# A routed expert FFN: the down projection with its two operands swapped

**Profile.** How to read it: one execution, slowest core, us unless ns; L and a number is a source line. 1 busy time by engine, 2 the same in 40 slices (tenths; PEclk the granted TensorE clock), 3 DMA queues, 4 the chain that set the end, 5 groups by cost and what they waited for, 6 DMA issues and landing times.

```text
span 1727.0 us, 36565 instructions
## 1 busy us (share of the span) xinstructions
PE 1639.9 (95%) x13990; PEld 1628.7 (94%) x13990; DVE 606.2 (35%) x1802; ACT 288.2 (17%) x692; POOL 296.6 (17%) x553
## 2 busy tenths in 40 slices
PE   7959999999999999999999999999999999999980
PEld 6849999999999999999999999999999999999980
DVE  4652333332333333323333333333333333333326
ACT  2511111111111111111111111111111111111112
POOL 1221111111111111111111110111111111111114
PEclk9969999999999999999999999999999999999995
DMA  9468877778888778888898888888888988888815
GB/s 362 186 222 274 272 257 254 268 283 274 286 291 282 269 265 284 297 294 300 281 306 280 290 289 272 286 296 310 284 302 289 304 289 293 293 283 286 286 25 202
DMA packets 230063, 473.35 MB, mean 274 GB/s; under 512 B 12993, under 2 KB 17689, under 8 KB 230039
## 3 DMA queue, kind: packets, MB, share of 16 engines
q1 hardware_dynamic: 214007, 430.72, 69.4%
q0 software_dynamic: 16032, 42.28, 11.2%
HBM read 438.30 MB, written 34.66 MB: 274 GB/s over the span
## 4 chain that ended last, share of the span: by engine, by line
PE 93%; DVE 2%; DMA 1%; ACT 1%; POOL 1%; issue 1%; SPq 0%; POOLq 0%; DVEq 0%
PE pair L535 57%; PE pair L550 28%; PE pair L509 2%; PE pair L519 2%; PE pair L419 1%; PE pair L492 1%; DVE fin L935 1%; PE pair L394 1%; PE pair L440 1%; DMA scale_b<-mix_scale 1%; ACT fin L604 1%; PE pair L522 0%; POOL x_t L959 0%; PE pair L503 0%; PE pair L430 0%
## 5 line engine op out<-in xcount | busy, mean ns | idle before, releaser
L535 PE MATMUL pair<-x_cols,raw 128*128 128x128 f32 (+3 forms) x8192 | 1005.2, 284 | 1.0 <-ACT x_cols L646 1.0
L535 PEld LDWEIGHTS pair<-x_cols,raw 128*128 128x128 f32 x8192 | 993.5, 196 | 1.4 <-ACT x_cols L646 1.4
L550 PE MATMUL pair<-act,raw 128*128 128x128 f32 (+3 forms) x4096 | 495.9, 280 | 0.0
L550 PEld LDWEIGHTS pair<-act,raw 128*128 128x128 f32 x4096 | 486.4, 190 | 0.0
L895 DVE TENSOR_SCALAR inner<-pair,bias_cur 128x154 f32<-128x154 f32 x256 | 96.9, 378 | 620.5 <-PE pair L535 620.5
L1022 POOL DMA_INDIRECT sum_rows<-y_rows,idx_cur x66 | 112.4, 1702 | 1043.9 <-issue 1013.0
L677 ACT ACTIVATE sig<-inner 128x154 f32<-128x154 f32 x256 | 85.1, 332 | 975.1 <-DVE inner L895 975.1
L914 DVE TENSOR_SCALAR y_cols<-pair,bias_cur 128x128 f32<-128x128 f32 x256 | 88.6, 346 | 396.9 <-PE pair L550 396.9
L655 ACT ACTIVATE y_rows<-pair,gate_cur 128x512 f32<-128x512 f32 x65 | 44.1, 678 | 344.6 <-PE pair L519 340.2
L896 DVE TENSOR_SCALAR inner<-pair,bias_cur 128x154 f32<-128x154 f32 x256 | 94.4, 369 | 0.0
L904 DVE TENSOR_TENSOR act<-up_gate,sig 128x154 f32<-128x154 f32 x256 | 81.7, 319 | 23.3
(11 more groups left out here) (129 smaller groups left out, 564.5 us busy)
## 6 DMA issues: line engine op xcount, KB each, us to landing
raw<-w_gu SPq DMA_DIRECT2D x128, 2048.0 KB, 8.4
raw<-w_dn SPq DMA_DIRECT2D x64, 2048.0 KB, 7.7
x_t<-x SPq DMA_DIRECT2D x8, 512.0 KB, 6.1
x_rows<-x_t SPq DMA_DIRECT2D x8, 512.0 KB, 3.1
sum_rows<-y_rows SPq DMA_DIRECT2D x8, 512.0 KB, 3.1
fin<-sum_rows SPq DMA_DIRECT2D x8, 512.0 KB, 6.5
out<-fin SPq DMA_DIRECT2D x8, 512.0 KB, 2.6
gb<-ln SPq DMA_DIRECT2D x4, 512.0 KB, 12.0
```

Source lines behind the costliest of these rows:

```text
L535: last = pe.matmul(ub[r][:, t * SLOTS:t * SLOTS + width], w[:, k, t], x_cols[:, k, 0:width], start=t == 0 and k == 0, stop=k == KD - 1, sk ...
L550: last = pe.matmul(ub[u % RING][:, t * SLOTS:t * SLOTS + width], w[:, k, t], act[:, k, 0:width], start=n == 0, stop=k == KD - 1, skip_grou ...
```

**Starting point.**

- time, median of 3: 1726.43 us (1726.21 to 1726.48)
- the profiled execution: 1728.79 us, span 1727.0 us
- TensorE busy, matmul / weight load: 95% / 94% of the span
- VectorE, ScalarE, GpSimd busy: 35%, 17%, 17%
- share of the ending chain on TensorE: 93%
- gate and up matmuls (L535): 8192 records, 1005.2 us
- down matmuls (L550): 4096 records, 495.9 us
- mean granted TensorE clock: 0.977 of full speed
- HBM traffic: 274 GB/s over the span

**Reference program.**

```python
def expert_ffn(xb, w_gu, b_gu, w_dn, b_dn):          # (R, 1024) rows of one expert
    h = xb @ w_gu + b_gu                             # w_gu (1024, 2048)
    g = jnp.minimum(h[..., 0::2], 7.0)
    up = jnp.clip(h[..., 1::2], -7.0, 7.0)
    glu = g * jax.nn.sigmoid(1.702 * g)
    return ((up + 1.0) * glu) @ w_dn + b_dn          # w_dn (1024, 1024)

logits = x2d @ router_w + router_b
top_vals, top_idx = lax.top_k(logits, 4)
gates = jax.nn.softmax(top_vals, axis=-1)
# y[t, k] = expert_ffn of token t by its k-th expert
out = jnp.einsum("tk,tkd->td", gates, y)
x = layer_norm(DEEPNORM_ALPHA * x + out, ffn_ln_g, ffn_ln_b)
```

**Change tried.** The down projection swaps its operands. A 128x128 block of activations (features by tokens) is stationary and 512 columns of the weights stream, so that the result has tokens on the partitions; 16 products replace 64 for the 128 main slots. The transposes back and the bias on VectorE go. The bias enters as a product instead: `select` is a one-hot choice of the expert's row, and `bias_rows` holds all experts' biases as a high and a low part in F32R; GpSimd prepares both. The tail slots, now 32, are computed in jobs wider than 128 by products with 32 stationary columns and 256 moving ones, each quarter of the output into its own group of 32 partitions (`down_tail`). The widest loop has 160 columns instead of 154. The two loads of down weights are issued when the job before has ended its down projection, and the next job's rows are transposed between the second and the third step of the down projection, into banks of the gate and up ring.

```diff
-SLOTS = 154
+SLOTS = 160
 TAIL = SLOTS - P
-            def down(j, u, width):
-                pe.wait_ge(s_raw[u // 2], j * 16 + 16)
-                pe.wait_ge(s_out_of, out_of(j, u - RING))
-                w = unit_of_raw(raw, u)
-                order = [(t, k) for t in range(2) for k in range(KD)]
...
-                    last = pe.matmul(ub[u % RING][:, t * SLOTS:t * SLOTS + width], w[:, k, t], act[:, k, 0:width],
-                                     start=n == 0, stop=k == KD - 1, skip_group_check=True)
-                last.then_inc(s_tile, 1)
+            def down(j, n, width):
+                h, k0 = down_unit(n)
+                pe.wait_ge(s_raw[GU // 2 + h], j * 16 + 16)
+                pe.wait_ge(s_act, j * GU + k0 + 4)
+                if n == 0:
+                    pe.wait_ge(s_yrow, rows_out(j))
+                    pe.wait_ge(s_select, j + 1)
+                if k0 == 0:
+                    pe.matmul(tb[h], select[:, :], bias_rows[:, h * 512:(h + 1) * 512], start=True, stop=False)
+                for k in range(k0, k0 + 4):
+                    end = k == KD - 1
+                    last = pe.matmul(tb[h], act[:, k, 0:P], raw[:, GU // 2 + h, k], start=False, stop=end)
+                last.then_inc(s_down, 2 if n == DN - 1 and width == P else 1)
+
+            def down_tail(j):
+                pe.wait_ge(s_xcol, j * 3 + 4)
+                apart(pe)
+                for c in range(QUARTERS):
+                    pe.matmul(tail_bank[c * TAIL:(c + 1) * TAIL, 0:QW], select[:, 0:TAIL].bitcast(F32),
+                              bias_rows[:, c * QW:(c + 1) * QW].bitcast(F32), start=True, stop=False)
+                for k in range(KD):
+                    for c in range(QUARTERS):
+                        last = pe.matmul(tail_bank[c * TAIL:(c + 1) * TAIL, 0:QW], act[:, k, P:SLOTS],
+                                         raw[:, GU // 2 + c // 2, k, c % 2 * QW:(c % 2 + 1) * QW],
+                                         start=False, stop=k == KD - 1)
+                last.then_inc(s_down, 1)
...
-                for u in range(UNITS):
-                    (gate_up if u < GU else down)(j, u, width)
-                    if u == 0:
-                        turn_y(j - 1, DN - 1)
+                for u in range(GU):
+                    gate_up(j, u, width)
                     if u == 2:
                         dispatch(j + 1)
-                    if u == GU - 1:
+                for n in range(DN):
+                    down(j, n, width)
+                    if n == 1:
+                        pe.wait_ge(s_out_of, out_of(j, GU - 1))
                         turn_x(j + 1)
-                    if u > GU:
-                        turn_y(j, u - GU - 1)
+                if width > P:
+                    down_tail(j)
...
                 for q in range(LOADS):
-                    sp.wait_ge(s_tile, unit_n(j - 1, 2 * q + 1))
+                    if q < GU // 2:
+                        sp.wait_ge(s_tile, unit_n(j - 1, 2 * q + 1))
+                    else:
+                        sp.wait_ge(s_down, down_n(j - 1, DN))
```

More of the change, by code:

```diff
@@ L65 @@
 DN = 4
-UNITS = GU + DN
+DN_STEPS = DN + 1
 COLS = 256
-LOADS = UNITS // 2
+LOADS = 6
 RAWS = LOADS
@@ L76 @@
     0, P, 2 * P + QP, 2 * P + QP + 2, 2 * P + QP + 4, 2 * P + QP + 6)
-K_END = K_BOFF + MORE + 2
+K_SEL = K_BOFF + MORE + 2
+K_END = K_SEL + EXPERTS
 C_BAND, C_FIRST, C_TRI = 0, GROUPS * P, 2 * GROUPS * P
@@ L91, in pool_n, with build_program @@
     return job * POOL_STEPS + n
-def build_program(nc, x, w_mix, mix_scale, ln1, ln2, router_w, router_b, w_gu, w_dn, biases, keep, consts,
-                  halo, out):
+def build_program(nc, x, w_mix, mix_scale, ln1, ln2, router_w, router_b, w_gu, w_dn, biases, b_dn, keep,
+                  consts, halo, out):
     x1_rows = nc.dram_tensor("x1_rows", [SEQ + SLOTS, D], F32).ap()
@@ L117, in build_program @@
         act = sb("act", [P, KD, SLOTS])
+        bias_rows = sb("bias_rows", [2 * EXPERTS, D], F32R)
+        select = sb("select", [2 * EXPERTS, P], F32R)
         inner = sb("inner", [P, 2, 2, SLOTS])
@@ L120, in build_program @@
         up_gate = sb("up_gate", [P, 2, SLOTS])
-        y_cols = sb("y_cols", [P, 2, 2, P])
-        y_tail = sb("y_tail", [P, 2, DN, TAIL])
         y_rows = sb("y_rows", [P, 2, D])
@@ L132, in build_program @@
         gate_cur = sb("gate_cur", [P, 2])
-        bias_next = sb("bias_next", [P, 3 * KD])
-        bias_cur = sb("bias_cur", [P, 3 * KD])
+        bias_next = sb("bias_next", [P, 2 * KD])
+        bias_cur = sb("bias_cur", [P, 2 * KD])
         rank = sb("rank", [P, NT, EXPERTS])
@@ L139, in build_program @@
         ident = kc[:, K_IDENT:K_IDENT + P]
+        b_raw = sb("b_raw", [2 * EXPERTS, D])
         cc = sb("cc", [P, C_END])
@@ L231, in build_program @@
         s_out_of = sem("s_out_of")
+        s_down = sem("s_down")
+        s_b_raw, s_b_rows, s_select = sem("s_b_raw"), sem("s_b_rows"), sem("s_select")
         s_in = sem("s_in")
@@ L235, in build_program @@
         s_act = sem("s_act")
-        s_ytr = sem("s_ytr")
         s_yrow = sem("s_yrow")
@@ L264, in unit_n, with down_n @@
         def unit_n(j, u):
-            return j * UNITS + u + 1
+            return j * GU + u + 1
         def out_of(j, u):
-            return j * UNITS + RING + u + 1
+            return j * GU + RING + u + 1
+        def down_n(j, step):
+            return j * DN_STEPS + DN_STEPS + step + 1
         def added(j):
             return j * 16 + 32
-        def y_turned(j, i):
-            return j * 4 + i + 2
         def rows_out(j):
@@ L293, in turned, with gate_up_weights, down_unit @@
                 return tail_bank[:, 0:2 * QP].rearrange("p (h q s) -> p h q s", h=2, q=QUARTERS)
[L294 to L301, removed]
+            return ub[piece + 1].rearrange("p (k s) -> p k s", k=4)
+        def gate_up_weights(u):
+            return raw[:, u // 2, :, u % 2 * COLS:(u % 2 + 1) * COLS].rearrange("p k (n t) -> p k t n", t=2)
+        def down_unit(n):
+            return n % 2, n // 2 * 4
         @block.sync
@@ L334, in _ @@
             sp.dma_start(x1_rows[SEQ + P:SEQ + SLOTS, :], zeros[0:TAIL]).then_inc(s_own, 16)
+            for i in range(2):
+                sp.dma_start(b_raw[i * EXPERTS:(i + 1) * EXPERTS, :], b_dn).then_inc(s_b_raw, 16)
             load_weights(0, 0)
@@ L361, in _ @@
                     if q == 2:
-                        sp.wait_ge(s_bcur, j * 3)
+                        sp.wait_ge(s_bcur, j * 2)
                         apart(sp)
                         sp.dma_start(bias_next[:, :], biases[e]).then_inc(s_bias, 16)
-            sp.wait_ge(s_bcur, jobs * 3)
+            sp.wait_ge(s_bcur, jobs * 2)
             apart(sp)
@@ L371, in _ @@
                 apart(sp)
-            sp.wait_ge(s_tile, jobs * UNITS)
+            sp.wait_ge(s_tile, jobs * GU)
+            apart(sp)
+            sp.wait_ge(s_down, down_n(jobs - 1, DN))
             apart(sp)
@@ L469, in _ @@
                     logits(i - 2)
-            pe.wait_ge(s_zero, 6)
+            pe.wait_ge(s_zero, 4)
             pe.wait_ge(s_mask, 1)
@@ L499, in turn_x @@
                     pe.wait_ge(s, job * 16 + 16)
-                if not isinstance(job, int):
-                    pe.wait_ge(s_yrow, rows_out(job - 1))
                 for h in range(2):
-                    last = pe.transpose(tail_bank[:, h * QP:(h + 1) * QP], x_rows[0:QP, 1, h * P:(h + 1) * P],
-                                        ident[0:QP, 0:QP])
+                    last = pe.transpose(tail_bank[:, h * QP:(h + 1) * QP], x_rows[0:QP, 1, h * P:(h + 1) * P], ident)
                 last.then_inc(s_xtr, 1)
@@ L508, in turn_x @@
                         k = 4 * piece + c
-                        last = pe.transpose(tb[piece][:, c * P:(c + 1) * P], x_rows[:, 0, k * P:(k + 1) * P], ident)
+                        last = pe.transpose(ub[piece + 2][:, c * P:(c + 1) * P], x_rows[:, 0, k * P:(k + 1) * P], ident)
                     last.then_inc(s_xtr, 1)
[L512 to L524, removed]
             def gate_up(j, u, width):
@@ L529, in gate_up @@
                 pe.wait_ge(s_out_of, out_of(j, u - RING))
-                w = unit_of_raw(raw, u)
+                w = gate_up_weights(u)
                 for t in range(2):
@@ L563, in _ @@
             pe.wait_ge(s_tab, 2)
+            pe.wait_ge(s_b_rows, 1)
             turn_x(0)
@@ L585, in _ @@
                     run_job(j, width)
-            turn_y(jobs - 1, DN - 1)
         @block.scalar
@@ L648, in y_out @@
             def y_out(j, half):
-                ac.wait_ge(s_ytr, y_turned(j, 2 * half + 1))
+                ac.wait_ge(s_down, down_n(j, 2 + half))
                 if half == 0:
@@ L657, in y_out @@
                 if half == 1:
+                    ac.wait_ge(s_down, down_n(j, DN))
                     ac.activation(y_rows[0:QP, 1, 0:QW], tail_bank[0:QP, 0:QW], ACT.Copy,
@@ L661, in gate_up_bias @@
             def gate_up_bias(job):
```

(60 more changed lines are left out.)

**After the run.** The kernel now needs 3.3% more time.

The kernel after takes 1784.43 us (1782.69 to 1786.01, four runs) against 1726.45 us before in the same comparison: a ratio of 1.0334 with a 95% interval of 1.0316 to 1.0352, that is 3.3% or 58 us slower. The profiled execution has a span of 1783.2 us, 56.2 us more than before, at the same mean granted clock of 0.977.

A forecast was written before the change was run, and what follows sets the result against it. The prediction took TensorE to bound the job loop: 164 us for the tail plus 4 us for wider jobs minus 64 us saved, net +104 us, giving 1831 us, range 1752 to 1985.

The forecast's parts named there:

- TensorE as the only bound: Job loop: TensorE is busy in nearly every slice, so changes to its time add up over 32 jobs; other engines have slack.
- The price of the tail: Tail product in 20 wide jobs: 64 records of 256 columns plus 8 of bias, about 8.2 us each, 164 us in all.
- half of the serial time: Tail products: only the next group's first record overlaps, halving 16 us one after the other to about 8.2 us.
- lower case: Tail products: all four column groups run at once, 4.1 us a job, giving about 1750 to 1765 us.
- The savings: Down projection and turning back: 1.3 us less in each of 12 jobs, 2.4 us in each of 20, 64 us in all.
- The old down projection: 128 matmul records a job that go: 14.8 us at width 128, on average 15.9 us in the wider jobs.
- The two bias products: New bias products of the main slots in each job's down projection: about 0.5 us for both.
- The new main records: New down projection of the main slots: 32 records of 512 columns at about 0.44 us, 14.1 us a job.
- the widths: Widest 3 jobs, 160 slots instead of 154: 6 more columns in 256 gate and up records, about 4 us.

**Why the prediction had the right direction and too much of it.**

**The main cause.** The kernel became 3.3% slower because the tail tokens (those beyond 128) of the 20 wide jobs among the 32 now need a pass of their own over all the down weights. That pass takes 4.16 us a job (0.57 us of bias, 3.59 us of 64 records), 83 us in all. With these 64 records left out and nothing else changed, the kernel took 1712.5 us, 0.9913 of the time before, instead of 1784.4 us. With weights stationary (held in the array while the tokens stream past), a job of width 136, which computes 136 token columns, was only 0.55 us longer than one of width 128 (47.83 against 47.28 us), because 8 more tokens are 8 more moving columns. With activations stationary, the columns that move are the weights', so 8 tail tokens cost the same as 32. A job of width 136 is now 4.39 us longer than one of width 128 (51.09 against 46.70 us). The jobs of width 128, where the swap works alone, gained 0.58 us each (47.28 to 46.70 us). Twelve of them cannot pay for ten jobs that lose 3.25 us, seven that lose 2.38 us and three that lose 2.4 us.

**TensorE as the only bound: right for the loop.** The forecast added up TensorE's time and gave VectorE, the weight loads into the array and DMA no part. VectorE's busy time fell by 102.5 us, the array's weight loads by 269 us, and the time rose all the same. With the tail products left out, the time fell by just their length, 71.9 us. The down weights that are now loaded later cost nothing: no wait of TensorE for them stands in either trace.

**The price of the tail, 8.2 us a job: the step that failed.** The forecast said that the two records of an fp32 product must follow each other in one column group, that records start in order, and that therefore only the next group's first would overlap: half of the serial time. Measured are 4.16 us, the full overlap that the forecast had given as its lower case at 4.1 us. That step alone put 81 us too much into the sum. The trace has 12 tail records in flight in 0.22 us where a single group has 3. A record does wait for the one before it in its own group (0.216 us from start to start), but it holds back no other group: the four first records ran together and then the four second ones. With the same products ordered group by group they took 11.44 us, and the kernel 1940.4 us. So the kernel's order of products, groups innermost, is what makes the overlap. The Trainium skill, "TensorEngine Tiling (Array Packing)", section Tiling Modes, says that with tiles of 128x32 the array makes four, and that different tiles can run matmuls in parallel. By that rule the trace agrees, with 64 records in 3.59 us, or 0.224 us for four.

**The savings, forecast at 64 us: too large.** What remains after the tail, the late start and the wider loop of 160 columns is about 37 us, 6 us of them from the dispatch (the small bf16 products that pick the next job's tokens), which the forecast did not have. So the forecast's own savings came to about 31 us. Two terms were mis-sized. The old down projection was priced by its busy time over its count, 14.8 us at width 128. That is a union of spans which reach into the next group's; from start to start the trace has 7.15 + 3.57 + 3.57 = 14.29 us, 0.5 us less to save in each of 32 jobs. The two bias products were put at 0.5 us together and take 0.43 us each: an F32R product has one record, but one of 512 columns is no faster than an fp32 record. That is 0.36 us in 32 jobs. Together they are 27 us of the 33 us that were missing; the rest was not traced. The new main records were priced well: 0.44 us forecast, 0.439 us measured.

**The start: missed.** GpSimd waited for the bias rows and converted them ahead of its additions in the first stage, though the first product that uses them is more than 100 us away. TensorE waited 8.6 us for the first of these additions, against 2.1 us before, and the loop began 8.1 us later. The other 1.5 us lie in the products just behind that wait (6.00 us against 4.48 us), where the granted clock was 0.51 of full speed for 3.2 us. With the conversion moved behind the additions the kernel took 1776.8 us, 7.6 us less.

**The sum.** 104 us were forecast. The tail takes off 81, the two mis-sized terms and the untraced rest add 33, the dispatch takes off 6, the late start adds 8, and the end and the widths take off about 2: 56 us, the difference of the two spans. That the time fell inside the forecast range (1752 to 1985 us) is partly luck. With the tail priced as measured, the forecast's other terms give about 1750 us, just below that range; misses in the other direction, 35 us together, brought the time back up. The widening of the slots was harmless: the kernel before with 160 slots had a ratio of 0.9997 (0.9987 to 1.0007).

**What to carry to other kernels.**

Ask what a product's time is proportional to before swapping its operands: with the weights moving, a few extra stationary tokens cost a whole second pass over the weights, and even a perfect four-way overlap only divides that pass by four. Price a group of instructions from its neighbours' starts in the timeline and not from busy time over count, when the saving hoped for is a few per cent of it. Put the preparation of data that is needed late behind the work that other engines are waiting for; one early wait on GpSimd cost 7.6 us here.

**What the runs showed of the hardware.**

- **Column groups overlap across the two records of fp32 products.** With groups innermost, 64 records of 256 columns on 32 stationary columns took 3.59 us; group by group they took 11.44 us.
- **Records of different groups do not start strictly in program order.** Group by group, three changes of group hid 11 steps of 0.216 us. If the next group's first record had to wait for the last one of the group before, a change could hide one step, and the 64 records would take 61 x 0.216 = 13.2 us; they took 11.44 us. The 16 records of the first group, 0.216 us apart from 242.46 us on, end their starts at 245.7 us, yet from 245.35 us on 6 records are in flight, which are two groups interleaved. So the next group's products started while some of the group before had yet to start. The Trainium skill, "TensorE: Matmul & The Clock Gate", Part 3, says that matmuls are monotone in program order in start and in end. This run's trace does not agree as to starts, and the measurement decides.
- **More stationary columns can be faster in bf16.** The dispatch took 0.59 us while half of its products had 104 stationary columns, and 0.41 us when all had 128. In the trace before, the weight loads of 104 columns took 129 ns each on average and those of 128 columns 97 ns. The kernel before with that one change showed it alone. The Trainium skill, "TensorE: Matmul & The Clock Gate", section "Weight-path perf modes — Fast Weight Load (FWL) and DoubleRow", says that the fast weight load is on when the number of weights is 128 and the type is not fp32. By that rule, the trace agrees.
- **A 512-column F32R product with 64 rows took 0.43 us,** as long as one 512-column record of an fp32 product.
